# Opening with fewer parameter loads on ScalarE and copies moved to it, and a last norm that scales behind the transposes

## What was changed

ScalarE issues 14 parameter loads instead of 27, and SyncE the rest. ScalarE then runs a small Silu on a zero before it waits for c. It takes over the four copies of x and the four copies of the parameter table out of PSUM; VectorE keeps the ada pieces. GpSimd clears `gate_w` behind its first three piece loads. `keep_busy` (matmuls of constants) behind the parameter transposes goes from 3 to 12. At the end ScalarE writes x times gain to `h` beside each square, TensorE sums squares with tokens on partitions and transposes `h` in between, and the reciprocal root, one value for each token, is applied while VectorE and ScalarE copy half of the result each.

```diff
-        ACT_PARAMS = 27
+        ACT_PARAMS = 14
...
-            nc.gpsimd.memset(gate_w[:, :, :, :, :], 0.0).then_inc(s["zeroed"], 1)
             for n in range(4 * ADA_PER_LAYER):
+                if n == ADA_SLOTS:
+                    nc.gpsimd.memset(gate_w[:, :, :, :, :], 0.0).then_inc(s["zeroed"], 1)
...
-                keep_busy(3)
+                keep_busy(12)
...
-            norm_sum()
-            pe.wait_ge(s["x_ready"], 10 * KB)
-            for tb in range(TB):
-                for g in range(2):
-                    b = tb * 2 + g
-                    fill(b)
-                    for k in range(4):
-                        ins = nc.tensor.transpose(bank[b][:, k * P:(k + 1) * P],
-                                                  x[:, 4 * g + k, tb * P:(tb + 1) * P], ident)
+            for j in range(KB // 2):
+                need("norm_sq")
+                for kb in (2 * j, 2 * j + 1):
+                    for tb in range(TB):
+                        mm(bank[4][:, tb:tb + 1], sq[:, kb, tb * P:(tb + 1) * P], ones[:, 0:1],
+                           start=(kb == 0 and tb == 0), stop=(kb == KB - 1), shared=True,
+                           inc="norm_sum" if kb == KB - 1 and tb else None)
+                need("final_x")
+                for kb in (2 * j, 2 * j + 1):
+                    for tb in range(TB):
+                        ins = nc.tensor.transpose(bank[2 * tb + kb // 4][:, (kb % 4) * P:(kb % 4 + 1) * P],
+                                                  h[:, kb, tb * P:(tb + 1) * P], ident)
+                if j % 2:
                     ins.then_inc(s["outT_psum"], 1)
...  ScalarE, opening
+                act.wait_ge(s["small_zero"], 1)
+                func(small[:, 0:1], small[:, 0:1], ACT.Silu)
                 need("c_psum")
                 tell(func(c_col[:, :, :].rearrange("p l k -> p (l k)"), bank[6][:, 0:2 * KB], ACT.Silu), "c_act", 6)
+                for g in range(4):
+                    need("x_psum")
+                    tell(func(x[:, 2 * g:2 * g + 2, :].rearrange("p k t -> p (k t)"), bank[2 + g][:, :], ACT.Copy),
+                         None, 2 + g)
+                    act.sem_inc(s["x_ready"], 2)
                 squares()
                 root()
+                need("x_psum")
+                packs = [bank[i][:, :].rearrange("p (k f) -> p k f", k=4) for i in range(2)]
+                for k, lo, n in ((0, 0, PACK1_ROWS), (0, 2, PACK2_ROWS), (1, 0, PACKF_ROWS), (1, 2, PACKF_ROWS)):
+                    ins = func(vcol[:, 4 * k + lo:4 * k + lo + 2, 0:n], packs[k][:, lo:lo + 2, 0:n], ACT.Copy)
+                tell(ins, "vcol_ready", 0, 1)
                 high(("rgx", 0, 0))
...  ScalarE, end
-            norm(None)
+            gain = vcol[:, 3, PACK2["final"]:PACK2["final"] + KB]
+            for j in range(KB // 2):
+                need("x_ready", 2)
+                func(region(j * 2 * T, 2 * T), x[:, 2 * j:2 * j + 2, :].rearrange("p k t -> p (k t)"),
+                     ACT.Square).then_inc(s["norm_sq"], 1)
+                for k in (2 * j, 2 * j + 1):
+                    ins = func(h[:, k, :], x[:, k, :], ACT.Copy, scale=gain[:, k:k + 1])
+                ins.then_inc(s["final_x"], 1)
+            need("norm_sum")
+            tell(func(small[:, 0:TB], bank[4][:, 0:TB], ACT.Sqrt, scale=1.0 / DM, bias=EPS), "norm_std")
+            need("outT_psum", 2)
+            need("final_scale")
+            for tb in range(TB):
+                func(region(2560 + tb * DM + 512, 512), bank[2 * tb + 1][:, :], ACT.Copy,
+                     scale=small[:, TB + tb:TB + tb + 1]).then_inc(s["out_sb_high"], 1)
...  VectorE, opening: the eight ada pieces with no copies between them
                 need("c_act")
-                for n in range(3):
+                for n in range(KB):
                     ada_piece(n)
...
+                    if n == KB - 3:
                         need("norm_std")
                         nc.vector.reciprocal(region(2048, T), region(2304, T))
...  VectorE, end
-            norm(vcol[:, 3, PACK2["final"]:PACK2["final"] + KB], x, "x_ready")
-            for b in range(4):
-                need("outT_psum")
-                tell(nc.vector.tensor_copy(region(2560 + b * 512, 512), bank[b][:, :]), "out_sb", b)
+            need("norm_std")
+            tell(nc.vector.reciprocal(small[:, TB:2 * TB], small[:, 0:TB]), "final_scale")
+            need("outT_psum")
+            for tb in range(TB):
+                ts(region(2560 + tb * DM, 512), bank[2 * tb][:, :], small[:, TB + tb:TB + tb + 1], ALU.mult)\
+                    .then_inc(s["out_sb"], 1)
```

More of the change, by code:

```diff
@@ L94 @@
 moe_hid moe_turned moe_ht_hi moe_ht_lo moe_hx_psum moe_hx_hi moe_gather_in moe_prep moe_spread_t
-moe_spread moe_added dn_down moe_y moe_y_low routing_psum logits_sb dn_psum z_up mla_sb half_used down_part rows_hi later_in norm_sq2 norm_sum2 norm_mean2
+moe_spread moe_added dn_down moe_y moe_y_low routing_psum logits_sb dn_psum z_up mla_sb half_used down_part rows_hi later_in small_zero final_x final_scale out_sb_high norm_sq2 norm_sum2 norm_mean2
 """
@@ L520, in _ @@
             for tb in range(TB):
-                sp.wait_ge(s["out_sb"], 2 * (tb + 1))
+                sp.wait_ge(s["out_sb"], tb + 1)
+                sp.wait_ge(s["out_sb_high"], tb + 1)
                 sp.dma_start(out[0, tb * P:(tb + 1) * P, :], region(2560 + tb * DM, DM)).then_inc(s["stored"], 16)
@@ L1459, in _ @@
             ffn("u", 1, F0["conv1"])
-            norm_sum()
-            pe.wait_ge(s["x_ready"], 10 * KB)
-            for tb in range(TB):
-                for g in range(2):
-                    b = tb * 2 + g
-                    fill(b)
-                    for k in range(4):
-                        ins = nc.tensor.transpose(bank[b][:, k * P:(k + 1) * P],
-                                                  x[:, 4 * g + k, tb * P:(tb + 1) * P], ident)
+            for b in range(5):
+                fill(b)
+            sq = region(0, KB * T).rearrange("p (k t) -> p k t", k=KB)
+            for j in range(KB // 2):
[11 more added lines that the diff above has]
+                if j % 2:
                     ins.then_inc(s["outT_psum"], 1)
@@ L1504, in start @@
                     act.dma_start(dst, src).then_inc(s["params"], 16)
+                act.wait_ge(s["small_zero"], 1)
+                func(small[:, 0:1], small[:, 0:1], ACT.Silu)
                 need("c_psum")
                 tell(func(c_col[:, :, :].rearrange("p l k -> p (l k)"), bank[6][:, 0:2 * KB], ACT.Silu), "c_act", 6)
+                for g in range(4):
[3 more added lines that the diff above has]
+                    act.sem_inc(s["x_ready"], 2)
                 squares()
                 root()
+                need("x_psum")
[3 more added lines that the diff above has]
+                tell(ins, "vcol_ready", 0, 1)
                 high(("rgx", 0, 0))
-                act.wait_ge(s["params"], 16 * N_PARAMS)
-                need("vcol_ready")
                 biased(mix_h_hi, 0)
@@ L2130, in start @@
             def start():
+                nc.vector.memset(small[:, 0:1], 0.0).then_inc(s["small_zero"], 1)
                 need("c_act")
-                for n in range(3):
+                for n in range(KB):
                     ada_piece(n)
[L2134 to L2142, removed]
+                    if n == KB - 3:
                         need("norm_std")
                         nc.vector.reciprocal(region(2048, T), region(2304, T))
[L2145 to L2150, removed]
                 dve.wait_ge(s["ada_used"], KB)
                 dve.sem_inc(s["ada_done"], 1)
+                need("vcol_ready")
                 low(("rgx", 0, 0))
```

## The computation

```python
def _rmsnorm(x, w, eps=1e-6):
    y = x * lax.rsqrt(jnp.mean(x * x, axis=-1, keepdims=True) + eps)
    return y * w
...
c_act = jax.nn.silu(c)
for layer in range(2):
    mod = c_act @ ada_w[layer] + ada_b[layer]          # 1024 x 6144 weights
    sh_m, sc_m, gt_m, sh_f, sc_f, gt_f = jnp.split(mod, 6, axis=-1)
    h = rms_norm(x, norm_mix_g[layer]) * (1 + sc_m) + sh_m
    x = x + gt_m * hybrid_mixer(h, ...)                # projections of h first
    ...
...
x = x + g2 * _conv_ffn(h, ...)                         # last layer of the second block
return _rmsnorm(x, final_norm_w)
```

## Where the time went without the edit

| what | value |
|---|---|
| time, median of three runs | 2317.3 us (2317.16 to 2319.09) |
| the profiled execution | 2321.58 us, its span 2319.8 us |
| TensorE busy | 2249.9 us (97%) |
| VectorE, ScalarE busy | 1762.0 us (76%), 1224.2 us (53%) |
| granted TensorE clock, 20 to 30, 30 to 40, 40 to 50, 50 to 60, 60 to 70 us | 0.76, 0.75, 0.50, 0.89, 1.00 |
| DMA, 30 to 40 us and 40 to 50 us | 367 and 329 GB/s |
| one ada piece on VectorE | 2.35 us |
| an ada piece, issue to landing, first 60 us | 5.3 / 7.1 / 12.7 us (least, median, most) |
| the first projection's first matmul | starts at 47.50 us |
| last norm: a ScalarE square of 128x512, the table load ahead of the root | 0.63 us, 1.28 us |
| last norm: the last residual of x starts, the first copy of the result starts | 2303.45 us, 2313.16 us |

### One profiled run, no edit

One profiled execution on the slowest core, in us unless ns is written; L12 is line 12 of the kernel. 1 busy time (PEld: TensorE's weight loads), 2 busy tenths in 40 slices (PEclk: granted clock), 3 DMA queues, 4 the chain that ended last, 5 costly groups with the idle time before them and its releaser, 6 DMA issues.

```text
span 2319.8 us, 33581 instructions
## 1 busy us (share of the span) xinstructions
PE 2249.9 (97%) x14003; PEld 2009.4 (87%) x14003; DVE 1762.0 (76%) x1893; ACT 1224.2 (53%) x1339; POOL 54.2 (2%) x101
## 2 busy tenths in 40 slices
PE   5999999989999999999999999999999999999997
PEld 4989999988888888888888888788899988888997
DVE  6987776868898998999989757777676664565675
ACT  2723444637777777667667545421555454324553
POOL 1000000000000000000000000000000000000000
PEclk7999999989999999999999989999999999999999
DMA  9887985649999999999999826748355363244552
GB/s 310 291 308 272 327 299 175 220 143 353 355 374 352 381 355 370 370 352 378 349 385 355 292 71 199 244 154 287 123 189 175 95 164 109 78 141 156 172 183 72
DMA packets 339040, 578.56 MB, mean 249 GB/s; under 512 B 48098, under 2 KB 208954, under 8 KB 326594
## 3 DMA queue, kind: packets, MB, share of 16 engines
q1 hardware_dynamic: 324185, 475.18, 60.1%
q0 software_dynamic: 13824, 100.67, 11.3%
q10 hardware_dynamic: 873, 0.49, 0.1%
HBM read 575.26 MB, written 1.05 MB: 248 GB/s over the span
## 4 chain that ended last, share of the span: by engine, by line
PE 85%; DVE 8%; ACT 3%; DMA 2%; issue 1%; ACTq 0%; DVEq 0%; SPq 0%
PE bank L560 84%; ACT arena L1498 2%; DVE ada_acc L2022 1%; DVE w_low L2014 1%; PE bank L1260 1%; DMA ada_in<-in_ada_w 1%; DVE arena L2022 1%; DVE arena L2014 1%; DMA ring<-in_ffn_w 1%; DVE arena L2500 1%; DVE x L2022 1%; ACT L1498 0%; ACT mix_hi L1498 0%; ACTq L1504 0%; DVE arena L2107 0%
## 5 line engine op out<-in xcount | busy, mean ns | idle before, releaser
L2014 DVE TENSOR_TENSOR w_low<-ring,moe_w_hi 128x2048 fp32r<-128x2048 f32 x264 | 594.4, 2285 | 14.2 <-ACT moe_w_hi L1498 12.8
L1498 ACT ACTIVATE moe_w_hi<-ring 128x2048 fp32r<-128x2048 f32 x264 | 505.6, 1918 | 152.7 <-DMA ring<-in_moe_w 92.1
L560 PE MATMUL bank<-moe_w_hi,hx_hi 128*128 128x512 f32 (+1 forms) x768 | 285.2, 378 | 2.0 <-DVE hx_low L2014 2.0
L560 PE MATMUL bank<-moe_w_hi,hx_low 128*128 128x512 f32 (+1 forms) x768 | 284.0, 376 | 0.0
L560 PE MATMUL bank<-h_hi,w_hi 128*128 128x256 f32 x1056 | 263.8, 287 | 6.2 <-DVE w_low L2014 4.4
L560 PE MATMUL bank<-h_hi,w_low 128*128 128x256 f32 x1056 | 261.8, 284 | 0.0
L560 PE MATMUL bank<-mix_h_hi,w_low 128*128 128x256 f32 (+2 forms) x848 | 245.9, 292 | 0.0
L560 PE MATMUL bank<-mix_h_hi,mix_hi 128*128 128x256 f32 x800 | 239.0, 301 | 4.9 <-ACTq L1495 2.4
L560 PE MATMUL bank<-h_low,mix_hi 128*128 128x256 f32 x800 | 216.9, 287 | 0.0
L560 PEld LDWEIGHTS bank<-h_hi,w_hi 128*128 128x128 f32 x1056 | 201.5, 191 | 10.2 <-DVE w_low L2014 5.0
L2022 DVE SCALAR_TENSOR_TENSOR ada_acc<-ada_in,c_col,ada_acc 128x2048 f32<-128x2048 f32 x84 | 197.2, 2347 | 12.9 <-DMA ada_in<-in_ada_w 6.5
(11 more groups left out here) (200 smaller groups left out, 4500.0 us busy)
## 6 DMA issues: line engine op xcount, KB each, us to landing
ring<-in_moe_w SPq DMA_DIRECT2D x264, 1024.0 KB, 6.1
ada_in<-in_ada_w POOLq DMA_DIRECT2D x96, 1024.0 KB, 7.2
ring<-in_w_in SPq DMA_DIRECT2D x56, 1024.0 KB, 5.5
ring<-in_ffn_w_up SPq DMA_DIRECT2D x44, 1024.0 KB, 7.7
ring<-in_ffn_w SPq DMA_DIRECT2D x33, 1024.0 KB, 8.0
ring<-in_ffn_w_down SPq DMA_DIRECT2D x22, 1024.0 KB, 4.9
ring<-in_w_out SPq DMA_DIRECT2D x16, 1024.0 KB, 5.3
ring<-in_w_br_mla SPq DMA_DIRECT2D x4, 1024.0 KB, 5.0
```

The lines of the kernel that those rows point to most:

```text
L560: ins = nc.tensor.matmul(out, lhsT, rhs, start=start, stop=stop, skip_group_check=shared)
L1498: return nc.scalar.activation(out, in_, f, **kw)
L2014: return nc.vector.tensor_tensor(out, a, b, op)
```

## Timing with the edit

The edit hardly moved the run time (-0.31%).

The changed kernel takes 2310.86 us (median of 20 runs) against 2318.72 us (median of 20 runs of the kernel before). The ratio is 0.9969, 95% interval 0.9959 to 0.9979: 7.2 us faster, between 4.9 and 9.5 us (the two medians lie 7.9 us apart). That is half of the 14.5 us that were forecast, and the median lies above the range.

The account below looks back on a forecast made before the run. TensorE was taken as the limit between two serial chains at the ends, so savings there should stay; 8.5 us (opening) plus 6 us (end) made 14.5 us, 0.6%, giving 2302.8 us, range 2298.5 to 2308.

Parts of the forecast that it names:

- 8.5 us for the opening: Opening: projection starts 9 to 10 us earlier, about 1 us taken back by later weights, leaving 8.5 us gained.
- 6 us for the end: End of the kernel: the last copy was placed near 2310.5 us, 6 us gained.
- Its account: End: full-width reciprocal (1.75 us), eight multiplications (3.26 us) and transposes with four serial copies leave the chain.
- the 2 us allowed: End: ScalarE's added squares and copies put it about 2 us behind the residual before the root and its table load.
- The step that failed: Opening: eighth ada piece ends near 31.5 us instead of 38.6 us, 7 us; projection starts 9 to 10 us earlier.
- The mis-sized term: Opening: an ada piece's landing takes some 6 to 7 us, within a slot round of about 9 us.
- its strongest way to no gain: Earlier SyncE loads and pieces crowd, opening's gain returns as mixer-weight waits, ScalarE's copies delay the root; about 2319 us.
- The first piece at 9.2 us: Opening: with thirteen issues fewer, 4.7 us off, the first ada piece starts near 9.2 us instead of 13.5 us.
- The clock term: Opening: twelve `keep_busy` matmuls give most modulation sums, 7.0 us at half clock, the higher clock; 2 to 3 us.
- "About 1 us" taken back by later weights: After the opening: later weights ride on transfers already at 330 to 370 GB/s, costing about 1 us of the lead.

## Review

### Why the prediction was half right: the end held, the opening did not

**The main cause of the measured gain is the end.** With the last norm's change alone on the kernel before, the ratio was 0.9978 (0.9966 to 0.9991), 5.1 us faster (3.2 us between the medians); with the opening's change alone it was 1.0006 (0.9992 to 1.0020), no gain that can be measured. Both changes together gave 7.2 us. The prediction had 8.5 us for the opening and 6 us for the end, and the trace has 6.2 us for the end (16.35 us from the last residual to the end of the span before, 10.2 us after). Its account held: the full-width reciprocal of 1.75 us became one of 0.17 us on two values for each partition, the eight multiplications (3.26 us) left the chain, two scaled copies on VectorE (1.41 us) run beside two on ScalarE (1.27 us), and ScalarE's added copies put the table load off by 1.4 us (it starts 3.12 us behind the start of the last residual, 1.71 us before), within the 2 us allowed.

**The step that failed: the eighth ada piece would end near 31.5 us, 7 us earlier, and the first projection would start 9 to 10 us earlier.** The piece ended at 38.57 us, as before (38.6 us), and the projection started 3.3 us earlier. The mis-sized term is the landing: the prediction took 6 to 7 us for each, from a trace in which ScalarE and SyncE shared the parameter loads more evenly and the first piece started at 13.5 us; there pieces four to eight took 5.3 to 7.6 us, median 6.5 us. In the changed kernel they took 6.0 to 10.9 us, median 9.2 us. After the change SyncE issues 33 parameter loads, its last lands at 27.2 us, and the fourth ada piece, in flight beside them, took 10.9 us. With SyncE's parameter loads held back, in one execution, the same piece took 6.5 us, pieces four to eight had a median of 5.4 us, and the eighth ended at 33.1 us; so these loads in flight are what held pieces four to six (10.9, 9.6 and 9.2 us in the changed kernel), not the raw rate or the three slots, and the later pieces were issued late by it. For the second and third piece VectorE still waited 1.17 and 0.25 us with the loads held back. With the 13 loads put back on ScalarE the piece took 7.4 us, but was issued 3.5 us later and landed at the same 22.9 us; that kernel's ratio was 0.9973 (0.9955 to 0.9990), no different from the change. The issue time saved on ScalarE was spent again in transfers. The prediction had named such crowding as its strongest way to no gain, but as a wait for the mixer's weights; it came in the pieces and in the parameters.

**A second wait that the prediction left out: the parameters.** The parameter transposes wait for the last of SyncE's loads, 27.2 us in the changed kernel, and the twelve `keep_busy` matmuls and the modulation sums follow them on TensorE. The matmuls ran from 28.61 to 39.01 us, and the sums began at 38.85 us without idle time before them. So pieces that were ready at 31.5 us would not have started the sums there. With the 13 loads back on ScalarE the same matmuls took 7.94 us; behind transposes that end at 28.6 us that gives an estimate of about 36.5 us at the earliest. Fewer `keep_busy` matmuls alone did not help either: with three, TensorE waited for the pieces until 38.28 us.

How small loads hold a large one is not shown. From 12 to 23 us, while the fourth piece was on its way, the DMA engines were busy throughout (share 1.02) and moved 331 GB/s; with SyncE's loads held back they were as busy (1.00) and moved 373 GB/s. Only behind that, from 24 to 28 us, did the share fall to 0.58 (184 GB/s), although the last parameter load landed at 27.2 us and the sixth piece at 28.1 us. That some engines were idle there while others still had work is a reading, not a finding: the kernel before had a share of 0.38 in the same stretch.

The Trainium skill, page "DMA: Bandwidth & Descriptors", section "Why a DMA increments its semaphore by 16 and not by 1", states that a load runs on up to 16 engines that finish independently, that only the full count means landed, and that a load uses the largest number of engines up to 16 that divides the sizes of the slowest dimension on both of its sides, on the queues of ScalarE and SyncE the lowest-numbered ones. The stretch at a share of 0.58 does not contradict that; which engines carried which load no run here shows.

**The first piece at 9.2 us** was 10.46 us. c was turned at 9.87 us, when the table of constants had landed, and not at 7.06 us as before: the pieces, issued at 1.25 us instead of 2.48 us, are in flight beside that table. SyncE's parameter loads are not what delays it: with them held back it landed at 9.66 us. That the earlier pieces do was argued from the traces and not tried alone.

**The clock term came true, 2 to 3 us forecast, 3.4 us measured, but partly by luck.** The 32 modulation sums took 3.63 us at a granted clock of 1.00 (2.4 GHz) instead of 7.00 us at 0.50 (1.2 GHz). With three `keep_busy` matmuls instead of twelve they took 6.98 us again and the projection started at 47.01 us. So nearly the whole lead of the projection, 44.22 us against 47.50 us, is the clock's; the pieces, which ended when they did before, gave nothing to it in that execution. The luck is in the timing: the twelve matmuls reached up to the sums only because the parameters came so late. With the 13 loads back on ScalarE the parameters were turned from 23.0 us on, the matmuls ended at 32.05 us, TensorE idled 5.69 us, the sums took 6.99 us, and the projection started at 46.47 us.

**"About 1 us" taken back by later weights** held as far as the trace shows, though it was meant for a lead of 9 to 10 us. SyncE's weight loads wait for the fifth piece, and that ended 0.4 us earlier. TensorE, 3.3 us ahead at the projection, idled 1.30 us in it for weights where it ran through before, and 2.5 us of lead were left at 74 us.

**Open:** the opening's lead of 2.4 to 3.3 us at 77 us stood in all three profiles that have the whole opening's change, yet the runs of the opening alone show at most 1.9 us. In the second execution of the opening alone it fell from 2.4 us at 112 us to 0.5 us at 165 us, with the granted clock at 0.87 from 138 to 164 us, against 0.93 in the others; in those two it lasted until 372 us, at 1.6 and 3.6 us. But the kernel with the change at the end alone, whose opening is that of before, was itself 0.4 us ahead at 76 us and 1.1 us at 372 us, so a lead of 1 us there can be mere scatter. Nor do the runs settle what the opening gives: alone it gave nothing that can be measured, yet the median of both changes together (2310.86 us) lies 3.7 us below that of the end alone (2314.52 us). Whether a low clock takes the lead back in most executions was not tried.

### What to carry to other kernels

Where many small loads move from one issuing engine to another, the issue time is the smaller half of the question: look at what large transfer is in flight beside them, take its landing time from a trace in which they overlap, and ask what waits for the last of the small loads. A chain of slots that are loaded again after use passes such a delay on to every later round. Matmuls that hold up the clock help only where they end close to the work that needs it, and that end moves with whatever they wait for. A factor for each token that commutes with a transpose is best applied behind it, on the copy that must be made anyway.

### What was not expected of the hardware

The same instructions take different times from one execution to the next, in steps. Between the same two ScalarE table loads (the 41st and the 43rd) it was 127.03 us in one execution of the opening alone and 130.02 us in another of the very same kernel; it was 130.01 us before and 134.63 us with three `keep_busy` matmuls. The granted clock of 1900 to 2050 us goes with it (third figure from the end of each line; TensorE busy 148.26 us in all), here before, after, and with three `keep_busy`:

```profile
1900.00:2050.00 150.00, 148.26 (x933) 125.41 (x932) 77.80 (x141) 63.39 (x104) 0.00 (x0) 0.95 0.36 114
```

```profile
1900.00:2050.00 150.00, 148.26 (x944) 124.68 (x944) 80.49 (x146) 63.83 (x104) 0.00 (x0) 0.98 0.36 113
```

```profile
1900.00:2050.00 150.00, 148.26 (x912) 125.17 (x911) 74.05 (x139) 58.97 (x100) 0.00 (x0) 0.92 0.33 103
```

At 0.98 the stretch is 3 us shorter than at 0.95, at 0.92 it is 4.6 us longer. Of the 10.8 us between the two profiled spans, 6.2 us are the end, 3.0 us this step (130.01 - 127.03) and 1.6 us the lead at 1909 us. A pair of profiles can't price a change of some microseconds here; the twenty runs of each kernel, which spread from 2306.38 to 2320.66 us and from 2312.11 to 2326.24 us, are needed for it.
